# Latent attention scores from the fifth unit on as three products of high and low parts

**Profile.** The page is one execution under the profiler, slowest core; times in us unless marked ns, Lnnn a source line. Parts: engine busy times, 40 slices in busy tenths (PEclk is TensorE's granted clock), DMA queues, the critical chain, the costliest instruction groups (busy, mean ns, idle before and its releaser), DMA issues. The chain is left out here.

```text
span 2836.1 us, 51236 instructions
## 1 busy us (share of the span) xinstructions
PE 2689.6 (95%) x21525; PEld 2077.8 (73%) x21525; DVE 1331.6 (47%) x2151; ACT 992.9 (35%) x1764; POOL 392.6 (14%) x334
## 2 busy tenths in 40 slices
PE   8988989999999999999999999999997888899998
PEld 7774664444444886666899999998886777788887
DVE  3224542323333514744576666664444554543445
ACT  4235331111111323255453333335374545433223
POOL 0005120000000401344100000000004564100000
PEclk9999999999999999999999999999999999999999
DMA  7527918999995212020112122212210000222232
GB/s 257 208 96 280 343 62 352 412 418 412 418 414 237 67 60 69 1 64 1 60 60 75 59 74 74 71 63 64 90 37 32 4 4 19 104 96 98 89 103 74
DMA packets 145227, 391.54 MB, mean 138 GB/s; under 512 B 17048, under 2 KB 75323, under 8 KB 132251
## 3 DMA queue, kind: packets, MB, share of 16 engines
q1 hardware_dynamic: 132810, 200.24, 20.7%
q10 hardware_dynamic: 12240, 188.75, 16.0%
HBM read 382.41 MB, written 5.77 MB: 137 GB/s over the span
## 5 line engine op out<-in xcount | busy, mean ns | idle before, releaser
L2431 PE MATMUL ps<-mlp_h_high,mlp_w_high 128*128 128x384 f32 (+2 forms) x512 | 171.9, 336 | 0.0
L2431 PE MATMUL ps<-mlp_h_high,mlp_w_low 128*128 128x384 f32 (+2 forms) x512 | 171.2, 334 | 0.0
L2431 PE MATMUL ps<-mlp_h_low,mlp_w_high 128*128 128x384 f32 (+2 forms) x512 | 171.1, 334 | 0.0
L2431 PE MATMUL ps<-mlp_x_high,mlp_w_high 128*128 128x384 f32 x456 | 153.4, 336 | 4.6 <-DVE mlp_x_low L2337 2.5
L2431 PE MATMUL ps<-mlp_x_high,mlp_w_low 128*128 128x384 f32 x456 | 152.4, 334 | 0.0
L2431 PE MATMUL ps<-mlp_x_low,mlp_w_high 128*128 128x384 f32 x456 | 152.4, 334 | 0.0
L2060 DVE TENSOR_TENSOR hT<-hT,ps 128x512 f32<-128x512 f32 x128 | 79.1, 678 | 92.5 <-PE ps L1886 92.5
L4070 PE MATMUL ps<-odd_x_high,conv_w_parts 128*128 128x512 f32 (+1 forms) x448 | 119.2, 354 | 0.0
L1891 PE MATMUL ps<-e_wg,aT 128*64 128x512 f32 x512 | 112.6, 592 | 2.6 <-DVE e_sel L2028 2.6
L1935 PE MATMUL ps<-ring,e_hidT 128*64 128x512 f32 x512 | 113.4, 595 | 0.0
L1891 PE MATMUL ps<-e_wu,aT 128*64 128x512 f32 x512 | 113.4, 595 | 0.0
(11 more groups left out here) (639 smaller groups left out, 6728.1 us busy)
## 6 DMA issues: line engine op xcount, KB each, us to landing
mlp_ring<-in_mlp_w_dram SPq DMA_DIRECT2D x64, 1024.0 KB, 5.1
e_wg<-in_w_gate_dram ACTq DMA_DIRECT2D x15, 4096.0 KB, 16.6
e_wu<-in_w_up_dram ACTq DMA_DIRECT2D x15, 4096.0 KB, 15.5
ring<-in_w_down_dram ACTq DMA_DIRECT2D x15, 4096.0 KB, 13.8
ring<-in_ada_w_dram SPq DMA_DIRECT2D x16, 2048.0 KB, 8.9
h_rest<-in_ada_w_dram SPq DMA_DIRECT2D x8, 2048.0 KB, 8.5
ring<-in_w_in_dram SPq DMA_DIRECT2D x6, 2048.0 KB, 10.5
proj_ring<-in_even_w_in_dram SPq DMA_DIRECT2D x8, 1024.0 KB, 5.2
```

The source lines that it names most:

```text
L2431: last = pe.matmul(out, wp, xp, start=start and i == 0, stop=stop and i == 2, skip_group_check=True)
```

**Timings so far.**

| what | value |
|---|---|
| time, median of 3 | 2836.07 us |
| span of the profiled execution | 2836.1 us |
| TensorE matmul busy, whole span | 2689.6 us (95%) |
| scores of the attention (L3212) | first record at 1229.2 us, last at 1337.7 us |
| in 1229 to 1345 us, ScalarE: exponentials | 28.7 us (32 of 898 ns) + 7.5 us (16 of 468 ns), sums 9.7 us |
| the same, ScalarE: evacuations (L3262) | 19.1 us (32 of 597 ns) + 6.1 us |
| the same, VectorE: maxima (L3284) | 30.6 us (32 of 958 ns) + 6.8 us |
| the same, VectorE: evacuations (L3295) | 13.2 us (32 of 412 ns) |
| the same, VectorE idle until scores were done (L3212) | 42.2 us before the long maxima, 12.3 us before the short |
| the same, GpSimd: divisions (L3311) | 46.9 us (32 of 1466 ns) + 9.8 us |

**Reference program.**

```python
def mla_attend(q, k, v):
    B, H, Lq, D = q.shape
    scale = MLA_QK ** -0.5
    nb = Lq // Q_BLOCK
    qb = jnp.moveaxis(q.reshape(B, H, nb, Q_BLOCK, D), 2, 0)

    def one(qblk):
        s = jnp.einsum('bhqd,bhkd->bhqk', qblk, k).astype(F32) * scale
        p = jax.nn.softmax(s, axis=-1).astype(v.dtype)
        return jnp.einsum('bhqk,bhkv->bhqv', p, v)
...
    att_l = mla_attend(mq_l, jnp.concatenate([mk_l, mk_c], axis=2), jnp.concatenate([mv_l, mv_c], axis=2))
...
        att_c = mla_attend(mq_c, mk_c, mv_c)
```

**Patch.** Queries and keys of a head are each split into a high part (a copy rounded to fp32r by ScalarE) and a low part (what is left, by VectorE). From unit 4 on, the scores are the sum of three fp32r products: high by high, high by low, low by high. Units 0 to 3 keep the one product in fp32. A split covers one head's queries or keys, 96 x 768 elements; there are 16 of them. The four of the first pair of heads are placed in steps 0 to 3, with the high parts up to two steps ahead; those of pair j+1 in four steps of pair j (t = 4, 6, 8, 10 of its twelve), high and low part in the same step. The parts lie in buffers of their own, partly over tiles no longer in use.

```diff
-        mla_units(E, qh, kh, V, project)
+        mla_units(E, qh, kh, V, project, nc.alloc_sbuf_tensor_at("mla_parts", [P, 7, 2, TT], FR, offset=linear_room))
...
+    part_high, part_low = sem("mla_part_high"), sem("mla_part_low")
+    PLAIN, PER_PAIR = 4, 12
     with ExitStack() as c:
         sb = lambda nm, s: c.enter_context(nc.sbuf_tensor(nm, s, FP))
+        last_parts = c.enter_context(nc.sbuf_tensor("mla_last_parts", [P, 2, TT], FR))
         pr, pT = sb("mla_pr", [P, 3, TT]), sb("mla_pT", [P, 2, 2, TT])
         neg, tot, inv = (sb(x, [P, n]) for x in ("mla_neg", "mla_tot", "mla_inv"))
+
+        def part(j, which, low, h2):
+            p = 4 * (j % 2) + 2 * which + low
+            return (parts[:, p] if p < 7 else last_parts)[0:QK, h2, :]
+
+        def whole(p):
+            j, h2, which = p // 4, p % 4 // 2, p % 2
+            return (kh if which else qh)[0:QK, 2 * j + h2, :], part(j, which, 0, h2), part(j, which, 1, h2)
+
+        def parts_at(t):
+
+            if t < PLAIN:
+                return t
+            j, m = (t - PLAIN) // PER_PAIR + 1, (t - PLAIN) % PER_PAIR
+            return 4 * j + m // 2 if j < HEADS // 2 and m in (0, 2, 4, 6) else None
         score = lambda u, L: E.ps[:, (u % 2) * 2 * BANK:(u % 2) * 2 * BANK + L]
         length = lambda u: TT - units[u][3]
 
@@ -3207,10 +3226,17 @@
                     j, i, h2, k0 = units[u]
                     if u >= 2:
                         pe.wait_ge(exped, u - 1)
+                    if u >= PLAIN:
+                        pe.wait_ge(part_low, 4 * j + 2 * h2 + 2)
                     for a in range(0, TT - k0, BANK):
                         b = min(a + BANK, TT - k0)
-                        last = pe.matmul(score(u, b)[:, a:b], qh[0:QK, 2 * j + h2, i * P:(i + 1) * P], kh[0:QK, 2 * j + h2, k0 + a:k0 + b],
-                                         start=True, stop=True)
+                        if u < PLAIN:
+                            last = pe.matmul(score(u, b)[:, a:b], qh[0:QK, 2 * j + h2, i * P:(i + 1) * P], kh[0:QK, 2 * j + h2, k0 + a:k0 + b],
+                                             start=True, stop=True)
+                            continue
+                        for m, (q_low, k_low) in enumerate(((0, 0), (0, 1), (1, 0))):
+                            last = pe.matmul(score(u, b)[:, a:b], part(j, 0, q_low, h2)[:, i * P:(i + 1) * P],
+                                             part(j, 1, k_low, h2)[:, k0 + a:k0 + b], start=(m == 0), stop=(m == 2))
                     last.then_inc(scored, 1)
 
                 def turns(u):
@@ -3269,11 +3295,23 @@
                     if i == 5:
                         act.wait_ge(summed, w + 1)
                         act.activation(E.aT[:, j, S:TT], E.bank(7, CTX), ACT.Copy).then_inc(ctx_out, 1)
+
+                def high(t):
+                    p = parts_at(t)
+                    if p is None:
+                        return
+                    if p >= 8:
+                        act.wait_ge(scored, PER_PAIR * (p // 4 - 1))
+                    raw, high_part, _ = whole(p)
+                    act.activation(high_part, raw, ACT.Copy).then_inc(part_high, 1)
+                high(0)
+                high(1)
                 for t in range(n + 6):
                     if 3 <= t <= n + 2:
                         take(t - 3)
                     if t < n:
                         exps(t)
+                        high(t if t >= PLAIN else t + 2 if t < 2 else n)
                     if t >= 6 and t % 2 == 0:
                         store((t - 6) // 2)
 
@@ -3295,11 +3333,21 @@
                         dve.tensor_copy(pT[:, u // 2 % 2, u % 2, BANK:TT], E.bank(5, TT - BANK)).then_inc(evac_v, 1)
                     else:
                         dve.sem_inc(evac_v, 1)
+
+                def low(t):
+                    p = parts_at(t)
+                    if p is None:
+                        return
+                    dve.wait_ge(part_high, p + 1)
+                    raw, high_part, low_part = whole(p)
+                    dve.tensor_tensor(low_part, raw, high_part.bitcast(FP), ALU.subtract).then_inc(part_low, 1)
                 for t in range(n + 3):
                     if t < n:
                         largest(t)
                     if 1 <= t <= n:
                         inverse(t - 1)
+                    if t < n:
+                        low(t)
                     if t >= 3:
                         take(t - 3)
```

More of the change, by code:

```diff
@@ L3125, in even_mixer @@
         cq, ckv = early[:, 0:3 * TT].rearrange("p (n t) -> p n t", n=3), early[:, 3 * TT:5 * TT].rearrange("p (n t) -> p n t", n=2)
+        linear_room = nc.sbuf_base
         kpe = sb("kpe", [P, TT])
@@ L3178, in even_mixer, with mla_units @@
         keys_and_gates(E, X, ckv, kpe, kh, gg, gate_dram)
-        mla_units(E, qh, kh, V, project)
-def mla_units(E, qh, kh, V, project):
+        mla_units(E, qh, kh, V, project, nc.alloc_sbuf_tensor_at("mla_parts", [P, 7, 2, TT], FR, offset=linear_room))
+def mla_units(E, qh, kh, V, project, parts):
     nc, sem = E.nc, E.sem
```

**After the run.** Run time went up by 1.6%.

The changed kernel takes 2884.57 us, the median of 5 runs (2876.5 to 2885.24), against 2837.36 us for 5 runs of the kernel before. The ratio is 1.0161 with a 95% interval of 1.0147 to 1.0174: 47 us slower by the medians. The profiled execution has a span of 2874.7 us, 38.6 us more than before's 2836.1. All of it comes from the latent attention: from the start of the first maximum to the start of the last evacuation it took 110.4 us (1232.1 to 1342.5) and takes 155.0 us now (1227.9 to 1383.0). The stages ahead of it were 4 us shorter in this execution and those behind it 2 us.

The account below looks back on a forecast made before the run. TensorE was taken to set the pace in the latent attention; twelve stalls of 2.7 us (32 us) less 10 us saved by shorter scores gave 22 us more, 2858 us, between 2844 and 2867 us.

Parts of the forecast that it names:

- Ten microseconds saved by three part products in place of one fp32 product: Scores in latent attention: 0.3 us saved in each of 28 long units, about 0.1 in 16 short, 10 us in all.
- Twelve waits of 2.7 us, 32 us: Twelve attention units: TensorE stalls 2.9 us, in short units 2.5, for VectorE's evacuation behind the low part; 32 us.
- Nothing for TensorE's clock after the waits: Latent attention after the stalls: no clock loss was counted, only that little is made good later; net 22 us more.

Follow-up runs that it names:

- splits in a harmless place: Changed kernel with the low part one step later, behind the evacuation, and all scores in one fp32 product, sixteen splits kept but unread: 2836.66 us, ratio 1.0015.

**Why the prediction was wrong.**

The prediction said 2858 us, 22 us more, between 2844 and 2867 us: twelve waits of TensorE worth 32 us, less 10 us saved by shorter scores. The kernel took 2884.57 us, 47 us more. The main cause that the prediction named is the measured one: **VectorE makes the low part, for which it must wait on ScalarE, ahead of an evacuation that TensorE needs.** What it left out is that these waits also bring TensorE's clock down. With nothing changed but those twelve subtractions, moved one step later and behind the evacuation, the kernel took 2829.95 us, 0.9991 of the kernel before, where the changed kernel took 1.0161.

- *Ten microseconds saved by three part products in place of one fp32 product: mis-sized.* They save 5 to 7. The prediction took 0.42 ns a column from a difference of two means and made 0.97 us of a unit of 768 keys. In the trace of the kernel with the subtractions moved, the six products of such a unit start at 1314.69, 1315.03, 1315.26, about 1315.50, 1315.62 and 1315.73, and the transposes start at 1315.85: 1.16 us. Each product of 512 columns takes 0.23 us and of 256 about 0.12; and the first takes 0.11 more than the second. Where nothing waits, eight long units with splits already made take 17.0 us and took 18.3 before: 0.16 us each instead of 0.3. For short units it is 0.05 us and not 0.1.
- *Twelve waits of 2.7 us, 32 us: right in mechanism and in sum, not in its two sizes.* The chain was laid out as exponential, high part, low part, evacuation, 4.3 us from the start of the maximum to the free buffer. The changed kernel's trace shows 1288.00 to 1292.33, 4.33 us. But waits of 2.9 us were expected in long units and of 2.5 us in short ones, and the six in long units took 2.65 us each, the six in short ones 2.92; that the mean comes out is in part luck. A thirteenth wait, of 1.26 us, stands ahead of them. At full clock the waits were worth 31.65 us, the difference over the same 32 units between the changed kernel with its waits filled with constant products (102.53) and the kernel with the subtractions moved (70.88). Single terms differ: the high part took 0.83 us where 0.72 was reckoned, the low part 0.95 where 0.86 was. The Trainium skill, "TensorE: Matmul & The Clock Gate", section "Architectural detail: the array is 16× 32×32, not 1× 128×128", says that ScalarE and VectorE take their instructions strictly in order. The trace agrees: VectorE's copy at 1291.77 stood behind a subtraction that had itself waited 1.86 us for ScalarE.
- *Nothing for TensorE's clock after the waits: the step that failed.* The sum treated the waits as time in which TensorE stands and then goes on at its old pace. It did not. The granted clock was 1.00 from 1240 us on before; with the waits, ten-microsecond slices show 0.66 to 0.87 for the most part, so that 24 output records took 2.74 us instead of 1.53. When the waits were filled with products that nothing reads, the clock was 1.00 again and the time fell to 1.0085 of the kernel before. From 1.0085 to 1.0161 is 0.76%, 22 us; in the two profiled executions the same difference is 16.8 us. Together with the 4 or 5 us that the products did not save, the 22 us make up the 27 us between the forecast and the measured time.
- *The clock falls with the waits, whatever the product.* With the order kept and all scores in fp32, the granted clock over the 32 units that hold the waits was 0.87 (1.00 before, 0.84 in the changed kernel), and the time was 2882.52 us against 2835.67. The kind of product is not without effect: the part products gave back nothing while the waits stood, as these 32 units took 119.15 us without them and 119.31 with them. TensorE waited longer with them for VectorE's evacuation (34.7 us against 32.7) and had the lower clock; how much each of the two took is not shown. The Trainium skill, "TensorE: Matmul & The Clock Gate", section "A second HAM failure mode: psum-queue depth-cycling", tells of a kernel in which TensorE idles briefly between groups so often that the clock swings between its two levels. The changed kernel's trace shows that pattern: thirteen waits of at most 2.9 us, 34.7 us in all.

Summed from unit 4 to 36, from before's 74.09 us: splits in a harmless place +0.9 (75.01), part products -4.1 (70.88), waits +31.65 (102.53), clock +16.8 (119.31). The last pair of heads gives back 1.5 us. These terms hold in this order only: taken with fp32 scores, the order of the low part costs 44.1 us at once, waits and clock together (75.01 to 119.15), and with part products 48.4 (70.88 to 119.31).

The clock costs 17 us in the pair of traces and 22 us by the ratios, whose intervals leave about 6 us either way. So the two do not contradict each other. The executions that were profiled lean to the smaller difference: that of the changed kernel was the fastest of its five (2876.5 us against a median of 2884.57), that of the filled kernel the slowest of its four (2861.43 against 2857.63).

**What to carry to other kernels.**

Work that waits for another engine goes behind everything in its queue that a third engine needs soon, and a step later, when its input has long been there; here both were done at once, and neither was tried alone. VectorE was busy for 48.8 of the 103 us from 1240 to 1343 us before the change. An engine so idle can still stop the others by the order of its queue: it is the chain through the queues that must be laid out, not the sums of busy time. And waits of TensorE that come in a series are to be priced with the lower clock behind them: here twelve of 2.6 us cost 32 us by themselves and some 20 us more by the clock.

**What the runs showed of the hardware.**

VectorE's subtraction of two tensors in SBUF stands while GpSimd divides. In the changed kernel GpSimd was mostly idle then, and the subtraction took a median of 0.954 us. With the low part moved a step later and behind the evacuation it fell on the divisions, and took up to 2.12 us. That kernel's timelines of VectorE and of GpSimd:

```profile
1270.87 0.41 DVE L3333 COPY mla_pT<-ps 128x256 f32<-128x256 f32 x1
1271.19 2.12 DVE L3343 TENSOR_TENSOR mla_parts<-mla_q,mla_parts 96x768 fp32r<-96x768 f32 x1
1273.30 0.96 DVE L3322 TENSOR_REDUCE mla_neg<-ps 128x1 f32<-128x768 f32 x1
```

```profile
1271.03 1.47 POOL L3361 TENSOR_TENSOR mla_pr<-mla_pr,mla_inv 128x768 f32<-128x768 f32 x1 [0.24 <-DVE mla_inv L3326]
```

The two overlap for 1.31 us (1271.19 to 1272.50), and the subtraction is 1.17 us longer; the division keeps its 1.47 us. So it is in all six steps with this overlap; in the three where the end of a division overlaps for 0.42 us, the subtraction takes 1.23 to 1.24 us. The copies from PSUM keep their 0.40 to 0.43 us beside a division. The Trainium skill, "GPSIMD Engine Reference", section "1. Specifications", says that the two engines share their SBUF interfaces and that instructions of VectorE with two SBUF inputs contend; this row is such a case. It cost little here: in that kernel TensorE waited 3.1 us in all for VectorE's evacuation.
